# One conditioning chunk moved from the first layer's mixer to the trunk: three products there become four

**Profiler page.** One profiled execution on the slowest core, in us unless ns is written; L12 is line 12 of the kernel. 1 busy time (PEld: TensorE's weight loads), 2 busy tenths in 40 slices (PEclk: granted clock), 3 DMA queues, 4 the chain that ended last, 5 costly groups with the idle time before them and its releaser, 6 DMA issues. The chain is left out here.

```text
span 814.8 us, 11101 instructions; the slowest of 8 cores (808.6 to 814.8 us)
## 1 busy us (share of the span) xinstructions
PE 758.4 (93%) x4652; PEld 569.7 (70%) x4652; DVE 279.5 (34%) x666; ACT 219.0 (27%) x493; POOL 33.2 (4%) x48
## 2 busy tenths in 40 slices
PE   4589999999999999899996999999998989999996
PEld 2076545655336444444575799999997988999995
DVE  2177503520000454467454721111117957111001
ACT  3046211110011643544443322210004244111111
POOL 0000000000004003000000000000000420000000
PEclk9799999999999999999999999999999999999999
DMA  9999566524658502102033998656655498999730
GB/s 273 330 322 306 203 249 271 217 82 167 262 214 275 165 0 67 38 0 104 1 117 87 312 308 318 232 208 240 253 230 208 111 154 280 315 342 346 270 157 29
DMA packets 19346, 164.23 MB, mean 202 GB/s; under 512 B 5592, under 2 KB 7384, under 8 KB 9952
## 3 DMA queue, kind: packets, MB, share of 16 engines
q1 hardware_dynamic: 17008, 158.88, 57.6%
q0 software_dynamic: 1280, 4.20, 1.9%
q10 hardware_dynamic: 1008, 0.44, 0.2%
HBM read 161.69 MB, written 1.82 MB: 201 GB/s over the span
## 5 line engine op out<-in xcount | busy, mean ns | idle before, releaser
L581 PE MATMUL PS<-weights,even_h_old 128*128 128x512 f32 x288 | 131.5, 603 | 0.8 <-ACT even_i_old L1053 0.8
L1587 PE MATMUL PS<-trunks_h,weights 128*128 128x166 f32 (+1 forms) x752 | 100.1, 293 | 0.0
L1587 PE MATMUL PS<-trunks_hidden,weights 128*128 128x166 f32 (+1 forms) x768 | 99.7, 291 | 0.0
L1587 PEld LDWEIGHTS PS<-trunks_hidden,weights 128*128 128x128 f32 x768 | 99.1, 190 | 0.0
L1587 PEld LDWEIGHTS PS<-trunks_h,weights 128*128 128x128 f32 x752 | 98.7, 190 | 0.0
L581 PEld LDWEIGHTS PS<-weights,even_h_old 128*128 128x128 f32 x288 | 53.5, 191 | 64.7 <-issue 61.5
L238 PE MATMUL PS<-weights,c_silu 128*24 128x512 f32 x352 | 46.7, 652 | 11.0 <-DMA weights<-in_ada 11.0
L1749 DVE TENSOR_TENSOR trunks_hidden<-trunks_hidden 128x166 f32<-128x166 f32 (+1 forms) x64 | 20.1, 316 | 106.5 <-ACT trunks_hidden L1651 106.5
L583 PE MATMUL PS<-even_h_new,weights 128*128 128x264 f32 (+1 forms) x256 | 50.1, 354 | 3.0 <-ACT even_h_new L916 2.1
L583 PEld LDWEIGHTS PS<-even_h_new,weights 128*128 128x128 f32 x256 | 43.1, 194 | 11.4 <-issue 6.7
L1645 ACT ACTIVATE trunks_terms<-PS 128x166 f32<-128x166 f32 (+1 forms) x32 | 9.5, 298 | 139.2 <-PE PS L1587 138.5
(11 more groups left out here) (305 smaller groups left out, 870.1 us busy)
## 6 DMA issues: line engine op xcount, KB each, us to landing
weights<-in_w SPq DMA_DIRECT2D x24, 2048.0 KB, 9.8
weights<-in_ada SPq DMA_DIRECT2D x22, 2048.0 KB, 8.7
weights<-in_even_in SPq DMA_DIRECT2D x9, 2048.0 KB, 10.5
trunks_weights_more<-in_w SPq DMA_DIRECT2D x8, 2048.0 KB, 9.8
weights<-in_even_out SPq DMA_DIRECT2D x2, 2048.0 KB, 9.3
trunks_weights_more<-in_ada SPq DMA_DIRECT2D x2, 2048.0 KB, 16.2
weights<-in_odd_in SPq DMA_DIRECT2D x2, 2048.0 KB, 9.5
weights<-in_odd_out SPq DMA_DIRECT2D x2, 2048.0 KB, 10.9
```

Source lines behind the costliest of these rows:

```text
L581: m = pe.matmul(bank, a(k), w[:, k * HALF:(k + 1) * HALF], start=(k == 0), stop=(k == KT - 1))
L1587: m = pe.matmul(PS[:, n % BANKS, 0:N], a, b, start=(k == 0), stop=(k == len(pairs) - 1))
```

**Timings so far.**

| what | before |
|---|---|
| median of 3 runs | 815.66 us |
| profiled execution: time, and span of its slowest core | 816.57 us, 814.8 us |
| spans of the 8 cores | 808.6 to 814.8 us |
| TensorE busy, granted clock of that core | 758.4 us (93%), 0.983 |
| VectorE, ScalarE busy | 279.5 us, 219.0 us |
| chunk products L238 | 24 chunks, 384 matmul records |
| two pairs of jobs after the trunk's first norm (L1555, 64 records) | 9.26 us from 466.15 us |

**Computes.**

```python
for l in range(DEPTH):                                   # DEPTH = 2
    mod = (jax.nn.silu(c) @ ada_w[l] + ada_b[l])[:, None, :]
    sh1, sc1, g1, sh2, sc2, g2 = jnp.split(mod, 6, axis=-1)
    h = rms_norm(x, norm_g[l, 0]) * (1 + sc1) + sh1
    ...                                                  # even_mixer (l = 0) or odd_mixer (l = 1) gives m
    x = x + g1 * rms_norm(m, norm_g[l, 1])
    h = rms_norm(x, norm_g[l, 2]) * (1 + sc2) + sh2
    x = x + g2 * rms_norm(mlp(h, mlp_w1[l], mlp_w2[l]), norm_g[l, 3])
```

**Patch.** The even layer now multiplies chunks 0 to 5 of layer 1 and layer 0's trunk chunks 6 to 9. The chunk that stood ahead of job 30 is gone from there, and job 31 has chunk 5 in place of 6. The fourth slot is still taken up from the trunk's first chunk on, which is now 6. At the norm after the mixer there are two chunks as before; at the norm after the MLP there are two, where there was one.

```diff
-ADA_EARLY = (range(4, 12), range(0, 7))
-ADA_AT = ((13, 14, 15, 16, 17, 18, 19, 20), (24, 26, 27, 28, 29, 30, 31))
+ADA_EARLY = (range(4, 12), range(0, 6))
+ADA_AT = ((13, 14, 15, 16, 17, 18, 19, 20), (24, 26, 27, 28, 29, 31))
 ADA_BEFORE = {JOBS[n]: [(l, c)] for l in range(2) for n, c in zip(ADA_AT[l], ADA_EARLY[l])}
-ADA_TRUNK = (range(7, 10), range(10, 12))
+ADA_TRUNK = (range(6, 10), range(10, 12))
...
-        core.stream = Stream(nc, top, weight_uses(ins), ("ada", 1, 7))
+        core.stream = Stream(nc, top, weight_uses(ins), ("ada", 1, 6))
```

**Estimate beforehand.** The prediction took TensorE as the bound where the chunk is removed, and gt's late load as the price at the norm. It summed -1.8 + 4.6 + 0.4 = +3.2 us, so 818.9 us, range 817.3 to 822.0.

**Outcome.** Change in run time: +0.8%.

The changed kernel takes 822.73 us (median of 4 runs, 822.27 to 823.05). Its ratio to the kernel before is 1.008, 95% interval 1.006 to 1.010: 0.8% slower, 6.5 us on 815.66. The prediction said 818.9 us and 817.3 to 822.0, so the direction was right, the size was too small, and the time lies 0.7 us above the range. A few runs in which one die ran at a lower clock are left out of this and all later comparisons.

The account below looks back on a forecast made before the run.

Parts of the forecast that it names:

- The gain of 1.8 us: Even layer: TensorE runs without a gap, one chunk product holds it 1.85 us, so removing it gains 1.8 us.
- The second product at the norm is nearly free: Norm after the MLP: TensorE idles 2.36 us before 617.36, and a second product fills 1.8 us of that.
- gt's load leaves when the last MLP chunk is released, and lands 8.4 to 9.5 us later: Norm after the MLP: gt's load moves back one slot, from 602.34 to 614.15, so gt lands at 622.6 to 623.7.
- The pair then makes up about 1 us: Jobs `a` and `gt`: operands ready once started, small waits of about 1 us vanish, pair ends 4.2 to 5.3 us later.
- The next load behind gt's adds 0.4 us: The load issued less than 2 us behind gt's may slow it, 0.4 us more in the likeliest case.
- One delay for all cores: Norm after the MLP: a single delay, the pair ending 4.2 to 5.3 us later, with no difference between cores given.
- VectorE's convolutions move by the same amount: After the pair: VectorE stands idle 3.98 us until the gate; its convolutions, on the chain to 660 us, move equally.

Follow-up runs that it names:

- the repeat on another chip: The changed kernel as it is, timed again beside the kernel before with only gt's load held back; ratio 1.0075 (1.0052 to 1.0097) to the kernel before.

**Why the prediction was right in direction and wrong in size.**

**The main cause.** The changed kernel is 0.8% slower because the weights of the gate, the chunk `gt`, arrive too late at the norm after the first layer's MLP. Four slots hold the last MLP chunk, two conditioning chunks and `a`, so gt's load has to wait until the last MLP chunk is released, after the norm's sums. With the kernel before changed only in that gt's load was held back to that moment, the time rose by 7.5 us (ratio 1.0092, 1.0072 to 1.0112). With the changed kernel altered only in its order of loads, and the fourth product moved behind the next jobs to suit, the loss was gone (0.9966, 0.9949 to 0.9983).

**The gain of 1.8 us: right.** The prediction took one chunk product off a TensorE without gaps in the even layer. From their first dense matmul to the first attention scores the cores took 1.7 us less in the mean (219.69 us, 221.39 before), and with the chunk left out entirely the kernel gained 2.1 us (0.9974, 0.9958 to 0.9989).

**The second product at the norm is nearly free: right.** The prediction put it into idle time of TensorE. It took 1.7 us (3.63 us for two products, 1.92 for one). With gt's load late and one product at the norm, the pair of jobs `a` and `gt` began 10.26 us after the first chunk product; with two products it was 10.32 on the same chip. No run had two products there and gt's load early.

**gt's load leaves when the last MLP chunk is released, and lands 8.4 to 9.5 us later: right.** It left at 614.59 us on the slowest core, and the matmul that needs it began at 624.28. Over the 8 cores the pair of jobs began 8.1 to 10.2 us after the issue (mean 9.1), a little wider than forecast. SyncE stood 11.5 us in its wait for the chunk product that released the slot, and from 612 to 614 us the core's DMA engines moved 0 GB/s. The Trainium skill, DMA: Bandwidth & Descriptors, section Anatomy of one DMA — SWDGE (gpsimd) path, says in general that a semaphore wait happens on the issuing sequencer, before dispatch. The trace agrees for this load, which SyncE issues.

**The pair then makes up about 1 us: this step failed.** The prediction let the late pair run without the small waits that it had before, about 1 us shorter than before, and didn't look at the granted clock. TensorE had been idle for 5.5 to 7.6 us. The windows of the slowest core show a granted clock of 0.50 (1.2 GHz) before the first matmul, and on all cores the entries of the pair took 0.76 us, where they take 0.45 at the full clock, for the first 4 to 6 us. On the slowest core the pair took 7.01 us, where the slowest core of the kernel before took 5.85: 1.2 us lost instead of 1.0 won. In the mean it took 7.11 instead of 6.36, so the norm cost 6.6 us and not 5.0. With 18 spare matmuls of 166 columns put into the wait, five cores kept the full clock and their pair took 4.59 us. With the last MLP chunk released 2.8 us earlier, half of the cores kept it, and the kernel took 1.0015 of the time before (0.9994 to 1.0036). The kernel before could have warned: on seven of its eight cores the clock fell inside the same pair (to 0.50 to 0.56 in a window of 2 us), after a wait of 2.36 us, and only its slowest core, from which the prediction read its rows, stayed at 1.00. The Trainium skill, TensorE: Matmul & The Clock Gate, section Loop structure matters more than you think, names this pattern: a long DMA wait ahead of a matmul makes it run at half the clock. The trace agrees.

**The next load behind gt's adds 0.4 us: of that size as far as is known.** With the MLP chunk released earlier, the load of `u` left 4.5 us behind gt's instead of 1.7, and from gt's issue to the pair it took 8.8 us in the mean instead of 9.1. That run moved gt's load as well, so this isn't shown by itself.

**One delay for all cores: the smaller part that was sized too small.** The metric is the slowest core. From the first chunk product of the norm to the end of the pair it took 7.6 us longer there (10.13 to 17.77), and 6.6 us longer in the mean. Half of this 1.0 us lies in the kernel before, whose slowest core was the only one that kept its clock through the pair (5.85 us, 6.36 in the mean). The other half lies in the load: on the slowest core the pair began 10.76 us after the first chunk product, in the mean 10.17. In the changed kernel the pair began 9.3 to 10.2 us after gt's issue on cores 1, 3, 5 and 7, and 8.1 to 9.0 on their neighbours 0, 2, 4 and 6. In each of these couples the core that issued later had the longer load. With spare matmuls in the wait, where core 0 was later than core 1 and core 2 later than core 3, it was 0 and 2 that took 10.1 us, and 1 and 3 took 8.2. It was so in all 20 couples of the five profiled runs in which gt's load waited for the last MLP chunk. The slowest core is the later one of its couple, so it gets the longer of two loads. How much that costs differs: in the repeat on another chip the two slowest cores took 17.10 and 17.65 us for the stretch, with a mean of 17.36. The Trainium skill, HBM Reference, section Specifications (TRN2), says that the two cores of a domain share its bandwidth. The traces fit that, but no run here stopped the neighbour's traffic or shows which cores form a domain, so it is argued and not shown.

**VectorE's convolutions move by the same amount: right.** From the end of the pair to the end of the last sum over the convolution it took 37.57 us before and 37.63 after, and the idle time of VectorE ahead of the gate grew from 3.98 to 11.61 us. Nothing behind gives the delay back.

**The sum.** With the terms as measured on the slowest core it is -1.8 + 7.6 = +5.8 us, inside the interval of the change (0.6 to 1.0%, 4.9 to 8.2 us). The forecast of +3.2 had 5.0 in place of 7.6. Of the missing 2.64 us, 2.16 lie in the pair, which lost 1.16 us instead of winning 1.0, and 0.48 in its start, which moved by 6.48 us (from 4.28 to 10.76 us after the first chunk product) and not by 6.0.

**What to carry to other kernels.**

Adding one item to a ring of buffers moves every later load back by one release. So look for the first consumer behind the new item, and for what has to be finished before its slot comes free; here the item was cheap and the next one paid. An item that isn't urgent belongs in the load order behind those that are: the same product, loaded and multiplied behind `a` and `gt`, made the kernel 0.3% faster instead of 0.8% slower. When a wait of several us appears in front of matmuls, add what the lower clock costs the matmuls behind it, and read the delay on the core that ends last.

**What the runs showed of the hardware that was not expected.**

- The pair of jobs got no slower as the wait ahead of it grew. After waits of 9.3 to 9.7 us (the kernel before with gt's load held back, cores 1, 3, 5 and 7) it took 6.4 to 6.9 us; after waits of 5.5 and 5.7 us (changed kernel, cores 6 and 2) it took 7.6 and 7.4. The clock came back at different points of the pair.
- Waits of 2.8 to 3.0 us left the clock at full for the whole pair on four cores (changed kernel with the MLP chunk released earlier, 4.59 us each). Waits of 2.0 to 2.3 us were followed by half clock inside the pair on three others (changed kernel with spare matmuls in the wait, 6.26 us each).
- The same 2 MB load took up to 2.6 us longer on one core than on its neighbour: 10.1 us from issue to first use on core 0 and 8.2 on core 1 with spare matmuls in the wait, 7.9 on core 0 and 10.5 on core 1 with gt's load held back. Each time it was the later of the two.
- In the kernel before, a wait of 2.36 us was followed by half clock inside the pair on seven cores, and by full clock on the eighth, which did the same work.
